# ScalarE's order in the seven-product units of a feed-forward stage: last w_hi copy and silu exchanged, high half moved behind the next unit's first copies

## The diff under test

In a seven-product unit ScalarE now copies the last w_hi of the unit (`block_done(b + 6)`) ahead of the second silu, not behind it. The high half of a tile (`high_hidden`) is no longer copied at the unit's end but inside the next unit, behind that unit's u2 copy and first w_hi copies; in a plain unit and in the last unit of a part it stays at the end. The waits of each instruction stay as they were, and the other engines' programs are unchanged.

```diff
+            def high_hidden(G, g):
+
+                act.wait_ge(hid_done, G + 1)
+                if G < KH // 2:
+                    act.wait_ge(t_pool, 4 * (G + 1))
+                elif G < KH:
+                    act.wait_ge(t_dve, 4 * (G - KH // 2 + 1))
+                nc.scalar.copy(hid_hi[g][:], sil[G % 2][:]).then_inc(hid_hi_done, 1)
 
             for p in range(NP):
                 for g in range(PARTS[p]):
...
                     else:
                         act.wait_ge(chunk_done, b + 1)
                         nc.scalar.copy(u2[G % 2][:], pair[up_pair(G)][:, 0:HALF]).then_inc(p1_done, 1)
-                        for n in range(b, b + 4):
+                        block_done(b)
+                        if g:
+                            high_hidden(G - 1, g - 1)
+                        for n in range(b + 1, b + 4):
                             block_done(n)
                         act.wait_ge(chunk_done, b + 5)
                         act.wait_ge(hid_ready, G - 1)
...
                         for n in range(b + 4, b + 6):
                             block_done(n)
                         next_ada(b + 1)
+                        block_done(b + 6)
                         act.wait_ge(comb_done, 5 * (G - PLAIN) + 5)
                         nc.scalar.activation(sil[G % 2][:, HALF:T], sil[G % 2][:, HALF:T], ACT.Silu)\
                             .then_inc(silu12_done, 1)
-                        block_done(b + 6)
-                    act.wait_ge(hid_done, G + 1)
-                    if G < KH // 2:
-                        act.wait_ge(t_pool, 4 * (G + 1))
-                    elif G < KH:
-                        act.wait_ge(t_dve, 4 * (G - KH // 2 + 1))
-                    nc.scalar.copy(hid_hi[g][:], sil[G % 2][:]).then_inc(hid_hi_done, 1)
+                    if G < PLAIN or g == PARTS[p] - 1:
+                        high_hidden(G, g)
                     if G == 2:
```

## The computation

```python
def swiglu(h, w_gu, w_down):
    gu = h @ w_gu
    g, u = jnp.split(gu, 2, axis=-1)
    return (jax.nn.silu(g) * u) @ w_down

h = adaln_pre(x, g_norm[l, 0], shift[:, 0], scale[:, 0])
x = x + FFN_RES * (1.0 + gate[:, 0])[:, None, :] * swiglu(h, w_ffn1_in[l], w_ffn1_out[l])
...   # then a mixer (attention and convolution) and a second SwiGLU
```

## Where the time went without the edit

| | before |
|---|---|
| device time, median of 3 runs | 768.18 us |
| the profiled execution: its time / its span | 758.06 us / 756.0 us |
| cores' spans in it | 745.4 to 756.0 us |
| TensorE (PE) busy, share of the span | 685.6 us, 91% |
| VectorE (DVE) | 595.7 us, 79% |
| ScalarE (ACT) | 337.2 us, 45% |
| GpSimd (POOL) | 286.9 us, 38% |
| chain that ended last | PE 55%, DVE 20%, issue 9%, DMA 8%, ACT 4%, POOL 3% |
| w_lo on VectorE, idle before it | 49.2 us, of which 49.0 until ACT's w_hi |

### One profiled run, no edit

One profiled execution on the slowest core, in us unless ns is written; L12 is line 12 of the kernel. 1 busy time (PEld: TensorE's weight loads), 2 busy tenths in 40 slices (PEclk: granted clock), 3 DMA queues, 4 the chain that ended last, 5 costly groups with the idle time before them and its releaser, 6 DMA issues.

```text
span 756.0 us, 10672 instructions; the slowest of 8 cores (745.4 to 756.0 us)
## 1 busy us (share of the span) xinstructions
PE 685.6 (91%) x4059; PEld 634.6 (84%) x4059; DVE 595.7 (79%) x779; ACT 337.2 (45%) x541; POOL 286.9 (38%) x174
## 2 busy tenths in 40 slices
PE   0458999999999999999999999999999997799994
PEld 0358999899999999999999999998888776688873
DVE  3898899788779988799878986677536766889975
ACT  4555441244422443243521343355435435688772
POOL 0466262444224614356133450431036505133332
PEclk9989999999999999999999999999999979799997
DMA  8855645453746355623554436239614417699990
GB/s 268 290 147 167 188 134 148 145 158 86 225 138 168 114 162 169 194 88 88 194 186 147 148 103 223 84 99 308 216 64 163 143 57 280 228 321 335 318 353 29
DMA packets 37635, 133.72 MB, mean 177 GB/s; under 512 B 4401, under 2 KB 4401, under 8 KB 37456
## 3 DMA queue, kind: packets, MB, share of 16 engines
q1 hardware_dynamic: 29232, 103.15, 42.7%
q10 hardware_dynamic: 8064, 29.36, 12.8%
q0 software_dynamic: 288, 0.52, 0.2%
HBM read 131.97 MB, written 0.52 MB: 175 GB/s over the span
## 4 chain that ended last, share of the span: by engine, by line
PE 55%; DVE 20%; issue 9%; DMA 8%; ACT 4%; POOL 3%; SPq 0%; POOLq 0%; DVEq 0%; ACTq 0%
PE pair L1468 50%; DVE w_lo L970 7%; DMA raw<-weights 5%; ACT w_hi L659 2%; DVE ub L1114 2%; POOL w_lo L538 2%; DVE ada_ring L976 2%; PE pair L1729 1%; DMA x<-xw 1%; DVE h_f L1040 1%; DMA ada_ring<-w_ada 1%; DVE op_lo L1164 1%; DVE sil L1151 1%; PE pair L1746 1%; DVE ada L976 1%
## 5 line engine op out<-in xcount | busy, mean ns | idle before, releaser
L970 DVE TENSOR_TENSOR w_lo<-raw,w_hi 128x512 fp32r<-128x512 f32 (+1 forms) x195 | 216.5, 1126 | 49.2 <-ACT w_hi L659 49.0
L659 ACT CAST w_hi<-raw 128x512 fp32r<-128x512 f32 (+1 forms) x212 | 169.8, 818 | 124.2 <-PE pair L1468 87.6
L1468 PE MATMUL pair<-op_hi,w_hi 128*128 128x320 f32 x600 | 188.8, 315 | 26.2 <-DVE b_lo L1047 13.1
L1468 PE MATMUL pair<-op_lo,w_hi 128*128 128x320 f32 x600 | 186.7, 311 | 0.0
L1468 PE MATMUL pair<-op_hi,w_lo 128*128 128x320 f32 x600 | 186.7, 311 | 0.0
L1468 PEld LDWEIGHTS pair<-op_hi,w_hi 128*128 128x128 f32 x600 | 113.9, 190 | 30.9 <-DVE b_lo L1047 14.1
L1468 PEld LDWEIGHTS pair<-op_lo,w_hi 128*128 128x128 f32 x600 | 114.1, 190 | 0.0
L1468 PEld LDWEIGHTS pair<-op_hi,w_lo 128*128 128x128 f32 x600 | 113.8, 190 | 0.0
L1468 PE MATMUL pair<-hid_hi,w_hi 128*128 128x320 f32 (+2 forms) x352 | 109.9, 312 | 3.8 <-DVE hid_lo L1169 2.5
L1468 PE MATMUL pair<-hid_lo,w_hi 128*128 128x320 f32 (+2 forms) x352 | 109.3, 311 | 0.0
L1468 PE MATMUL pair<-hid_hi,w_lo 128*128 128x320 f32 (+2 forms) x352 | 109.3, 310 | 0.0
(11 more groups left out here) (196 smaller groups left out, 1003.0 us busy)
## 6 DMA issues: line engine op xcount, KB each, us to landing
raw<-weights SPq DMA_DIRECT2D x164, 512.0 KB, 6.9
ada_ring<-w_ada ACTq DMA_DIRECT2D x56, 512.0 KB, 4.4
ada<-w_ada SPq DMA_DIRECT2D x10, 512.0 KB, 7.6
ada_ring<-w_ada SPq DMA_DIRECT2D x6, 512.0 KB, 10.7
x<-xw SPq DMA_DIRECT2D x8, 320.0 KB, 8.4
bias<-bias_rows SPq DMA_DIRECT2D x8, 320.0 KB, 8.0
row<-rows SPq DMA_DIRECT2D x1, 1536.0 KB, 15.3
s_row<-c_row SPq DMA_DIRECT2D x1, 512.0 KB, 9.8
```

The costliest lines, as they stand in the source:

```text
L659: nc.scalar.copy(block_part(w_hi, n, 0, width(n)), source(n)).then_inc(hi_done, 1)
L970: nc.vector.tensor_tensor(lo, source(n), hi.bitcast(F32), ALU.subtract).then_inc(lo_dve, 1)
L1468: mm = nc.tensor.matmul(dst, a, b, start=first and i == 0, stop=read_between or (last and i == 2), skip_group_check=read_between)
```

## Timing with the edit

The kernel now needs 1.2% less time.

With the change the kernel took 749.89 us (median of 4 runs, 749.21 to 812.58); the kernel before, with one more run, 765.25 us (757.62 to 781.96, 4 runs). The ratio is 0.9875, 95% interval 0.9836 to 0.9914: about 9.5 us of 762 us (0.0125 × 762.32), with 6.6 to 12.5 us inside the interval. The executions far above the others (781.96 us, and 812.58 us with a granted clock of 0.81 to 0.85 on cores 4 to 7) are left out of ratios. The change is within 2%.

What follows compares the result with a forecast made beforehand. In the seven-product units VectorE, waiting for ScalarE, was held to cause TensorE's gaps of 8.2 us; up to 1.55 us a unit off VectorE's loop should recover 7 us: 768.2 - 7 gives 761 us, range 753 to 769.

Steps and rivals of the forecast that it cites:

- What bounds the units: Seven-product units: TensorE nearly always busy, its gaps, 8.2 us over nine waits, end on VectorE combinations; TensorE should become the bound.
- The first wait: Seven-product unit: VectorE waits 1.05 us for the last w_hi copy, which stands behind the silu; the change removes this.
- The second wait: VectorE waits 0.50 us for the next unit's first w_hi copy, which stands behind the high half; the change removes this.
- The sum, 7 us: Seven-product units: 7 of the 8.2 us of TensorE's gaps recovered, as VectorE may still cause small waits.
- The stated time, 761 us: Whole kernel: 768.2 us before minus 7 us gives 761 us, range 753 to 769.
- the class, within 2%: Whole kernel: time within 2% of before, chance 0.90; faster by over 2% 0.07, slower by over 2% 0.03.
- The way to the other side: w_hi copies behind the high half and a late w_hi delaying the silu: about 1 us in all 18 units, near 786 us.

## Review

### Why the prediction was right on the gain and wrong on one of its two sources

**The main cause.** The kernel became faster, ratio 0.9875 (0.9836 to 0.9914), because the last w_hi copy of a seven-product unit no longer waits behind a silu that itself waits for VectorE. That exchange alone gave 0.9907 (0.9872 to 0.9942), and shortened the stretch of seven-product units (from the second unit's u2 copy to the last one's) by as much as the full change: from 303.0 to 296.1 us on core 4. VectorE had set the pace inside the parts, mostly 13.7 us a unit with 1.05 us idle for that copy; without the idle time most units stand 12.3 to 12.7 us apart.

**What bounds the units: right.** The prediction said that TensorE's gaps came from VectorE. Before, nine waits of 8.2 us in all ended on a VectorE combination on the slowest core; after, none did. TensorE became the bound in most units: its 84 products come every 0.147 us, 12.3 us in all, and the units after the change stand mostly 12.32 us apart. Not every trace of VectorE is gone: on cores 4 and 5 TensorE's weight loads still waited 0.8 and 0.7 us for its combinations.

**The first wait, 1.05 us of VectorE for a unit's last w_hi: right.** With the w_hi exchange alone most units went from 13.7 to about 12.7 us, which is about 1 us less. That is still 0.4 us more than TensorE needs, but a part has only four or five units, and the lag hardly reached TensorE: its weight loads waited 0.8 and 1.3 us in all for VectorE's combinations on two cores, against 6.9 us before.

**The second wait, 0.50 us of VectorE for the next unit's first w_hi: this step failed.** The prediction took both idle times of VectorE off its loop, "up to 1.05 + 0.50 = 1.55 us a unit". With the high half alone moved, the 0.50 us wait vanished and no time was gained (ratio 1.0053, 0.9990 to 1.0115): the w_lo behind the wait grew from 1.48 to 2.06 us and ended when it would have ended anyway. It subtracts two SBUF tiles while GpSimd makes hid_lo out of two SBUF tiles, and it ended about 0.55 us after hid_lo, whether it had started 0.1 or 0.8 us after hid_lo's start. With GpSimd's subtraction replaced by a memset, in the kernel with the high half alone moved, the same w_lo took 0.69 us. The Trainium skill, page "SBUF — State Buffer", section "Who interferes with whom", says that a VectorE instruction with two SBUF inputs contends with a GpSimd instruction that reads SBUF and not with one that only writes it; the trace agrees, 2.06 us beside the subtraction and 0.69 us beside the memset. The row with the wait carried the sign: its w_lo took 1.48 us, and the one behind the first wait 0.69 us.

With the memset the stretch fell to 295.5 to 296.8 us on cores 0 to 3, though the 1.05 us wait was still there. So VectorE's loop had to lose about 1 us a unit. Taking GpSimd's subtraction out of that w_lo's way did it as well as ending the first wait; ending the 0.50 us wait did not. What the earlier w_hi does give is a chance for the w_lo to start before hid_lo. Where it did, in the full change, it took 0.69 us; but then the next w_lo met hid_lo instead, and took 1.67 us. That is worth little here: the full change and the w_hi exchange alone both took 295.7 to 296.1 us over the stretch on the two cores read.

**The sum, 7 us: right in size, and made up differently.** The stretch of seven-product units gained 6.9 and 7.5 us on the two cores read. The first wait alone paid for it, since 1.05 us is already a little more than the 0.9 us that a gap cost TensorE. That the sum held without the second wait is luck. A part of the gain is something the sum had left out: a wait of the down products for a part's last hid_lo, 1.1 and 1.6 us on these cores, hardly there after the change.

**The stated time, 761 us: too high; the class, within 2%: right.** The 7 us were taken off a median of three runs, 768.18 us, one of which was 781.96 us. The measured 749.89 us lies below the range of 753 to 769. Off the lowest of the three, 762.32 us, the same 7 us give 755 us; off the profiled execution, 758.06 us, which was known too, 751 us. The interval of the ratio, 6.6 to 12.5 us, holds the 7 us; a later comparison of the same kernel on other runs gave 0.9923 (0.9885 to 0.9962).

**The way to the other side didn't show.** The prediction feared about 1 us a unit from w_hi copies behind the high half and from a silu held up by a late w_hi. The stretch became shorter on all eight cores, and after the change the second silu waited 3.3 us in all on the slowest core, each time for VectorE's combination and not for a copy.

### What to carry to other kernels

On an engine that works in strict order, look for an instruction whose inputs are ready but which stands behind one that waits for a slower engine; if that slower engine in turn waits for it, exchanging the two can shorten the loop by the wait (here by about 1 us of 1.05). Before an idle time is counted as a gain, look at the instruction behind it: if it takes much longer than its fellows of the same shape (here 1.48 us against 0.69 us), something else may hold it, and starting it earlier then only makes it longer. Take a saving off the lowest runs or state it as a ratio, not off a median of few runs with an outlier among them.

### What the runs showed of the hardware

- A VectorE subtraction of 128x512 with both inputs in SBUF took 0.69 us when it started before GpSimd's subtraction of 128x640, or beside a GpSimd memset, and 2.06 us when it started 0.22 us after GpSimd's subtraction. In the other order, in the kernel after, GpSimd's subtraction took 1.9 to 2.1 us, not 1.73 us. In the profile this shows as a long instruction, not as a wait, and VectorE appears as wholly busy.
- The hold is not special to hid_lo. On the slowest core before, 61 of the w_lo of 128x512 between 140 and 473 us took more than 0.8 us. Each ended 0.54 to 0.56 us after a GpSimd operation that had started before it, 12 times hid_lo and 49 times a sum of weights; over 0.68 us each they add up to 45 us of VectorE's busy time. For the sums of weights this is read from the ends alone, as no run took them away. One of them, with its sum of weights (ends 355.35 and 354.80 us):

```profile
353.99 1.36 DVE L970 TENSOR_TENSOR w_lo<-raw,w_hi 128x512 fp32r<-128x512 f32 x1
```

```profile
353.26 1.54 POOL L583 TENSOR_TENSOR wsum<-wsum,raw 128x512 f32<-128x512 f32 x1
```

- On core 2 of the kernel after, TensorE stood idle for 2.8 us, and then its granted clock fell to 0.58 over 4 us, near the lower of its two levels (1.2 of 2.4 GHz). Its products came 0.147 us apart at first and then, from 149.30 to 152.50 us, 0.267 us apart. Of the products 17 stand in those 4 us, where the full pace gives 27. The row has the stretch, PE busy and count, PEld, DVE, ACT, POOL, then the clock, DMA share and GB/s:

```profile
148.60:152.60 4.00, 3.96 (x17) 3.99 (x18) 4.00 (x6) 0.62 (x1) 3.37 (x3) 0.58 0.09 9
```
